# Decoder step: projection weights packed four tiles to a ring place, first weight sums ahead of the token factor, ScalarE's copies moved to their tiles

### What does this kernel compute?

```python
    x = x + (jax.nn.sigmoid(ga) * branch_a + jax.nn.sigmoid(gb) * branch_b) @ w_o   # 1024 x 1024
    h2 = _rmsnorm(x, norm_ffn)
    x = x + (jax.nn.silu(h2 @ w_ffn_gate) * (h2 @ w_ffn_up)) @ w_ffn_down           # 1024 x 2816, twice, and back
    h3 = _rmsnorm(x, norm_ple)
    x = x + jax.nn.sigmoid(h3 @ w_ple_gate) * (p_l @ w_ple_proj)                    # w_ple_proj: 256 x 1024
```

### Which lines change?

- `w_ple_proj` is loaded, rounded and lowered as two items of 2 x 512 columns ("ple", four tiles in each) instead of eight items of 2 x 128; `project` makes the eight tiles out of them, with a semaphore `pp_done` for tiles inside an item. The items of f = 1 therefore follow the first FFN tile's gate and up by four places: S1 and A11 take the place of gate 0, S2 and S4 that of up 0, A12 and S3 that of ple 0.
- VectorE makes the first weight sum S1 before the token factor, and the lower parts of S1, S2, S4 between the quadrants; the first tile's own `lead_out` moves to the end of this stretch. In the w_o tiles VectorE no longer lags its squares and lower parts by one tile.
- ScalarE's explicit `round_weights` calls are gone: what a place frees is rounded by `round_freed` at the tile that frees it (in `lead_gate`, `lead_up`, after pp tile 3 and at the end).
- For f = 1 the order is S1, A11, S2, S4, A12, S3.

```diff
@@ -91,7 +91,7 @@
     for j in range(DC):
         tiles += [w_in("gb", j + 1)] * (j + 1 < DC) + [square("att", j, "w_att_out", "o", HP)]
     tiles += [square("wo", j, "w_o", "m") for j in range(DC)]
-    pp = [square("pp", j, "w_ple_proj", "p", PD // P) for j in range(DC)]
+    pp = [("pp", j, []) for j in range(DC)]
     for f in range(LEAD):
         tiles += [square("gate", f, "w_ffn_gate", "h"), square("up", f, "w_ffn_up", "h")]
     tiles += pp
@@ -103,6 +103,7 @@
 
 TILES = plan_tiles()
 UNITS = [(t, k, u) for t, (_, _, us) in enumerate(TILES) for k, u in enumerate(us)]
+PACK = UC // (PD // P)
 FIRST = {}
 for _n, (_t, _k, _u) in enumerate(UNITS):
     FIRST.setdefault(TILES[_t][:2] if TILES[_t][0] != "down" else ("down", TILES[_t][1], _u[1] // FA), _n)
@@ -119,10 +120,10 @@
 
     out = []
     for f in range(f0, f0 + fn):
-        if f == f0:
-            out += [("A11", f), ("S1", f), ("A12", f), ("S2", f), ("S4", f), ("S3", f)]
-            if f > LEAD:
-                out[0:2] = [("S1", f), ("A11", f)]
+        if f == LEAD:
+            out += [("S1", f), ("A11", f), ("S2", f), ("S4", f), ("A12", f), ("S3", f)]
+        elif f == f0:
+            out += [("S1", f), ("A11", f), ("A12", f), ("S2", f), ("S4", f), ("S3", f)]
         elif f < f0 + fn - 1:
             out += [("A11", f), ("S1", f), ("A22", f - 1), ("S2", f), ("A12", f), ("S4", f), ("S3", f)]
         else:
@@ -134,13 +135,16 @@
 for _n, (_t, _k, _u) in enumerate(UNITS):
     if TILES[_t][:2] == ("down", 0):
         _f0, _fn = BLOCK_PARTS[_u[1] // FA]
+        if _f0 == LEAD:
+            ITEMS += [("ple", 0), ("ple", 1)]
+            LOADS += [("ple", 0), ("ple", 1)]
         ITEMS += part_products(_f0, _fn)
         LOADS += [(_w, _f) for _f in range(_f0, _f0 + _fn) for _w in ("gate", "up")]
     ITEMS.append(("unit", _n))
     LOADS.append(("unit", _n))
 ITEM = {_i: _k for _k, _i in enumerate(ITEMS)}
 LOAD = {_l: _k for _k, _l in enumerate(LOADS)}
-SPAN = [2 if _i[0] == "unit" else 1 for _i in ITEMS]
+SPAN = [2 if _i[0] in ("unit", "ple") else 1 for _i in ITEMS]
 HALF, IN_HALF = [], []
 for _k in range(len(ITEMS)):
     if SPAN[_k] == 2 and len(IN_HALF) % 2:
@@ -405,6 +409,7 @@
         bq_lo_pool, bq_lo_dve = sem("bq_lo_pool"), sem("bq_lo_dve")
         s_sum, s3_sum, s_lo = sem("s_sum"), sem("s3_sum"), sem("s_lo")
         v1_ok, p5_ok, u2_ok, silu_ok = sem("v1_ok"), sem("p5_ok"), sem("u2_ok"), sem("silu_ok")
+        pp_done = sem("pp_done")
         lead_sc, lead_si, lead_sq, lead_hm = sem("lead_sc"), sem("lead_si"), sem("lead_sq"), sem("lead_hm")
         c11_ok, c12_ok, c22_ok, c21_ok, hm_ok = sem("c11_ok"), sem("c12_ok"), sem("c22_ok"), sem("c21_ok"), sem("hm_ok")
         y_turned, y_half = sem("y_turned"), sems("y_half", 2)
@@ -470,8 +475,7 @@
             eng.wait_ge(w_loaded[load % RING], 16 * (load // RING + 1))
 
         raw_slot = dict(B11=1, T1=3, B21=5, T2=7, B22=9, B12=11, T3=11)
-        hi_order = (("B11", "T1", "B21", "T2", "B22", "T3", "T4") if LEAD == 1
-                    else ("B11", "T1", "B21", "B22", "T2", "T3", "T4"))
+        hi_order = ("B11", "T1", "B21", "T2", "B22", "T3", "T4")
 
         def raw_quad(b):
 
@@ -500,6 +504,17 @@
 
         def got_tile(eng, t):
             eng.wait_ge(w_used, ITEM[("unit", LAST_UNIT[t])] + 1)
+
+        def got_projected(eng, j):
+
+            if j % PACK == PACK - 1:
+                eng.wait_ge(w_used, ITEM[("ple", j // PACK)] + 1)
+            else:
+                eng.wait_ge(pp_done, (PACK - 1) * (j // PACK) + j % PACK + 1)
+
+        def packed(ap):
+
+            return ap.rearrange("p (c v) n -> p c (v n)", c=PD // P)
 
         def got_product(eng, kind, f):
             eng.wait_ge(w_used, ITEM[(kind, f)] + 1)
@@ -537,7 +552,7 @@
                 eng.wait_ge(xn_ok, c + 1)
 
 
-        U = {k: FIRST[(k, 0)] for k in ("iq", "ik", "q", "k", "v", "xr", "ga", "gb", "wo", "gate", "pp", "pg")}
+        U = {k: FIRST[(k, 0)] for k in ("iq", "ik", "q", "k", "v", "xr", "ga", "gb", "wo", "gate", "pg")}
         start_order = (TT, 0, 1, 2, 3)
 
         def columns(t):
@@ -560,20 +575,23 @@
                 kind, f = LOADS[k]
                 if kind == "unit":
                     _, _, (w, r0, rc, c0, cc, _, _) = UNITS[f]
+                elif kind == "ple":
+                    w, r0, rc, c0, cc = "w_ple_proj", 0, PD // P, P * PACK * f, P * PACK
                 else:
                     w, r0, rc, c0, cc = "w_ffn_" + kind, 0, DC, P * f, P
                 if k >= RING:
-                    kind, f = LOADS[k - RING]
-                    if kind == "unit":
-                        lo_ready(sp, ITEM[(kind, f)])
-                    elif kind == "gate":
+                    before, f = LOADS[k - RING]
+                    if before in ("unit", "ple"):
+                        lo_ready(sp, ITEM[(before, f)])
+                    elif before == "gate":
                         lo_ready(sp, ITEM[("A12", f)])
                         sp.wait_ge(s_sum, sums_before("S4", f) + 1)
                     else:
                         lo_ready(sp, ITEM[("A22", f)])
                         sp.wait_ge(s_sum, sums_before("S1", f) + 1)
                 src = a[w][0, P * r0:P * (r0 + rc), c0:c0 + cc].rearrange("(c p) n -> p c n", p=P)
-                sp.dma_start(wraw[:, k % RING, 0:rc, 0:cc], src).then_inc(w_loaded[k % RING], 16)
+                dst = packed(wraw[:, k % RING]) if kind == "ple" else wraw[:, k % RING, 0:rc, 0:cc]
+                sp.dma_start(dst, src).then_inc(w_loaded[k % RING], 16)
 
             def pages(dst, pool, b, got):
 
@@ -746,6 +764,10 @@
                     load = LOAD[(kind, f)]
                     act.wait_ge(w_loaded[load % RING], 16 * (load // RING + 1))
                     dst, src = operand_of(whi, k)[:, 0:rc, 0:cc], wraw[:, load % RING, 0:rc, 0:cc]
+                elif kind == "ple":
+                    load = LOAD[(kind, f)]
+                    act.wait_ge(w_loaded[load % RING], 16 * (load // RING + 1))
+                    dst, src = operand_of(whi, k), wraw[:, load % RING]
                 elif kind in ON_DVE:
                     act.wait_ge(s_sum, sums_before(kind, f) + 1)
                     dst, src = operand_of(whi, k), sum_bank(kind)
@@ -1160,7 +1182,7 @@
             def projected(j):
 
                 t = NTH[("pp", j, 0)]
-                got_tile(act, t)
+                got_projected(act, j)
                 read_tile(sc.copy(two(pp[:, j, :]), acc(t)), t)
 
             def quadrant_hi(b):
@@ -1193,32 +1215,27 @@
                 got_tile(act, NTH[("up", LEAD - 1, 0)])
                 sc.copy(f_up[:, f, :], hmul[f % 2][:]).then_inc(f_hi, 1)
 
-            pp0 = ITEM[("unit", U["pp"])]
             token_root(1)
             lead_gate(0)
             lead_silu(0)
             lead_up(0)
             quadrant_hi("B11")
-            for j in range(4):
-                projected(j)
-                round_freed(pp0 + j)
-                if j == 1:
-                    quadrant_hi("T1")
+            projected(0)
+            projected(1)
+            quadrant_hi("T1")
+            projected(2)
+            projected(3)
+            round_freed(ITEM[("ple", 0)])
+            projected(4)
             quadrant_hi("B21")
-            projected(4)
-            round_weights(ITEM[("A11", LEAD)])
             projected(5)
             quadrant_hi("T2")
-            round_weights(ITEM[("S1", LEAD)])
             projected(6)
-            round_weights(ITEM[("A12", LEAD)])
+            quadrant_hi("B22")
             projected(7)
-            quadrant_hi("B22")
             quadrant_hi("T3")
-            round_weights(ITEM[("S2", LEAD)])
             quadrant_hi("T4")
-            round_freed(pp0 + 6)
-            round_freed(pp0 + 7)
+            round_freed(ITEM[("ple", 1)])
             lead_upper(0)
 
             def product_copy(kind, f):
@@ -1762,12 +1779,8 @@
                 t = FIRST_TILE["wo"] + j
                 got_tile(dve, t)
                 read_tile(v.tensor_tensor(two(x[:, j, :]), two(x[:, j, :]), acc(t), ALU.add), t)
-                if j >= 1:
-                    add_square(0, j - 1)
-                    gained_lo(0, j - 1, R_FFN)
-            add_square(0, DC - 1)
-            gained_lo(0, DC - 1, R_FFN)
-            token_factor(1)
+                add_square(0, j)
+                gained_lo(0, j, R_FFN)
 
             def normed(c):
 
@@ -1830,29 +1843,29 @@
                     if ITEMS[later][0] == "S1" and ITEMS[later][1] in [f0 for f0, _ in BLOCK_PARTS]:
                         weight_sum(*ITEMS[later])
 
-            pp0 = ITEM[("unit", U["pp"])]
+            weight_sum("S1", LEAD)
+            token_factor(1)
             lead_scale(0)
             for c in range(HC):
                 ins = normed(c)
             ins.then_inc(hn_ok, 1)
             dve.wait_ge(hn_ok, 1)
             mixed(1, "B12", "B11")
+            sum_lower("S1", LEAD)
             for c in range(HC, DC):
                 ins = normed(c)
```

(51 more changed lines are left out.)

### What did one profiled run look like?

How to read it: one execution, slowest core, us unless ns; L and a number is a source line. 1 busy time by engine, 2 the same in 40 slices (tenths; PEclk the granted TensorE clock), 3 DMA queues, 4 the chain that set the end, 5 groups by cost and what they waited for, 6 DMA issues and landing times.

```text
span 1017.7 us, 19363 instructions
## 1 busy us (share of the span) xinstructions
PE 981.4 (96%) x7593; PEld 934.5 (92%) x7593; DVE 601.5 (59%) x972; ACT 490.7 (48%) x905; POOL 495.9 (49%) x359
## 2 busy tenths in 40 slices
PE   6999999899999999999999969999999999999997
PEld 4986899789999998989999959999999999999997
DVE  5126899588996454423366887731577414754586
ACT  5334233588995434433333655531455413554455
POOL 2423452156887454434353286663466634654440
PEclk9999999999999999999999979999999999999999
DMA  6633356543222342232361223342233431333302
GB/s 191 196 51 88 105 162 186 177 125 83 74 79 63 105 104 68 59 88 74 90 199 40 74 74 97 104 129 80 63 105 104 125 104 42 105 88 113 112 1 88
DMA packets 168635, 102.13 MB, mean 100 GB/s; under 512 B 12498, under 2 KB 160626, under 8 KB 168290
## 3 DMA queue, kind: packets, MB, share of 16 engines
q1 hardware_dynamic: 168546, 100.91, 35.1%
HBM read 93.26 MB, written 7.63 MB: 99 GB/s over the span
## 4 chain that ended last, share of the span: by engine, by line
PE 87%; DVE 6%; DMA 2%; ACT 2%; issue 1%; SPq 1%; POOL 0%; DVEq 0%; ACTq 0%; POOLq 0%
PE psD L2271 55%; PE psD L2314 21%; PE psX L2212 2%; PE psX L2508 1%; PE psX L2577 1%; PE held L2601 1%; PE held L2212 1%; PE psX L2395 1%; PE psD L2697 1%; DMA x<-x_saved 1%; DVE T_lo L1785 1%; DVE rawq L1775 1%; DMA wraw<-in_w_in 0%; DVE xn L1366 0%; DVE rawq L1780 0%
## 5 line engine op out<-in xcount | busy, mean ns | idle before, releaser
L2055 POOL TENSOR_TENSOR wlo<-wraw,whi 128x256 fp32r<-128x256 f32 (+3 forms) x229 | 373.8, 1644 | 400.3 <-ACT whi L758 399.9
L2271 PE MATMUL psD<-h_hi,whi 128*128 128x272 f32 (+1 forms) x1168 | 251.1, 296 | 0.6 <-POOL wlo L2055 0.5
L2271 PE MATMUL psD<-h_hi,wlo 128*128 128x272 f32 (+1 forms) x1168 | 243.0, 290 | 0.0
L2271 PE MATMUL psD<-h_lo,whi 128*128 128x272 f32 (+1 forms) x1168 | 242.4, 289 | 0.0
L758 ACT CAST whi<-wraw 128x1024 fp32r<-128x1024 f32 (+3 forms) x178 | 148.5, 835 | 112.4 <-PE psD L2271 88.0
L2271 PEld LDWEIGHTS psD<-h_hi,whi 128*128 128x128 f32 (+1 forms) x1168 | 184.7, 189 | 12.5 <-issue 9.5
L2271 PEld LDWEIGHTS psD<-h_lo,whi 128*128 128x128 f32 (+1 forms) x1168 | 184.3, 189 | 0.0
L2271 PEld LDWEIGHTS psD<-h_hi,wlo 128*128 128x128 f32 (+1 forms) x1168 | 183.7, 190 | 0.0
L2314 PE MATMUL psD<-T_hi,whi 128*128 128x272 f32 x336 | 98.5, 293 | 4.4 <-issue 4.3
L2314 PE MATMUL psD<-T_hi,wlo 128*128 128x272 f32 x336 | 98.0, 292 | 0.0
L2314 PE MATMUL psD<-T_lo,whi 128*128 128x272 f32 x336 | 97.6, 290 | 0.0
(11 more groups left out here) (333 smaller groups left out, 1799.6 us busy)
## 6 DMA issues: line engine op xcount, KB each, us to landing
wraw<-in_w_in SPq DMA_DIRECT2D x48, 512.0 KB, 4.4
wraw<-in_w_ffn_gate SPq DMA_DIRECT2D x22, 512.0 KB, 3.9
wraw<-in_w_ffn_up SPq DMA_DIRECT2D x22, 512.0 KB, 3.9
wraw<-in_w_ffn_down SPq DMA_DIRECT2D x16, 512.0 KB, 3.7
kpg<-in_cache_k SPq DMA_DIRECT2D x16, 256.0 KB, 3.0
wraw<-in_w_rnn_out SPq DMA_DIRECT2D x8, 512.0 KB, 4.6
wraw<-in_w_o SPq DMA_DIRECT2D x8, 512.0 KB, 6.4
wraw<-in_w_ple_gate SPq DMA_DIRECT2D x8, 512.0 KB, 3.7
```

Of the source, the lines that this page charges most:

```text
L2055: ins = g_.tensor_tensor(lo[:, r0:r1, 0:cc], raw[:, r0:r1, 0:cc], hi[:, r0:r1, 0:cc].bitcast(F32), ALU.subtract)
L2271: ins = te.matmul(psD[0:cc, b0 + half, 0:HT], w[:, c, 0:cc], m[:, k0 + c, HT * half:HT * (half + 1)], start=(part == 0 and c == 0 and w is ...
```

### How fast was the old version?

| | |
|---|---|
| median of 3 executions | 1018.2 us (1017.28 to 1019.97) |
| the profiled execution's own time | 1019.38 us, its span 1017.7 us |
| TensorE busy | 981.4 us, 96% of the span |
| VectorE, ScalarE, GpSimd busy | 59%, 48%, 49% |
| mean granted TensorE clock | 0.993 |
| first FFN tile's gate sum of squares ends, token factor starts | 565.8 us |
| first and last pp matmul start | 574.6 and 586.4 us |
| first and last matmul start of the f = 1 products A11 to S3 | 592.5 and 610.1 us |
| ScalarE's last table load before the products | 569.73 us, 1.28 us long |

### Faster or slower?

Slower: a run takes 1.1% more time than it did.

The changed kernel takes 1030.3 us (median of 5, 1025.95 to 1030.91) against 1018.2 us: ratio 1.0109, 95% interval 1.0091 to 1.0127, so 1% slower. Its profiled execution took 1030.34 us with a span of 1028.6 us, 10.9 us over the span before. A single profiled execution can lie some us off its kernel's median.

The account below looks back on a forecast made before the run. TensorE was taken to bound the kernel. The waits in the projections and before S2 were to end the products 5.1 us later; less clock loss and a leaner w_o stage made that 4.3, so 1022.5 us, range 1016 to 1026.

Parts of the forecast that it names:

- ScalarE is held by S4's sum and stops the projections for 7 us: Projections: ScalarE rounds S4 before B11 and the first pp copy; TensorE idles 7 us, half-clock restart costs 2.4 us more.
- ScalarE's copies of the products then wait for `lead_out`, and S2 has four products behind it where there were three: Before S2: `lead_upper` waits for `lead_out` until 605.5; S2 starts near 606.8 against 604.07, four products left, not three.
- The leaner w_o stage may give a little back: In the w_o stage: a small gain, part of why 4.3 us slower was taken instead of 5.1.
- S4's lower part and the next sum 1.3 us: VectorE's stretch before `lead_out`, after three lower quadrants: S4 and the next sum were to take 1.3 us.
- the six products A11 to S3 ending 5.1 us later: FFN products: 48 matmuls, half at half clock, were to end at 615.3 against 610.2, 5.1 us lost.
- less clock loss: TensorE's half-clock stretches: with less of this loss, only 1 us of the change's loss would be left.
- If ScalarE isn't held, most of 14 us is gained, 1007 us: Strongest opposite case: projections run through, products start at 587, most of 14 us gained, about 1007 us; faster had 0.14.
- the 14 us: Possible gain together from TensorE's gaps of 5.8 us before the first FFN product and 4.3 before S2, plus 4 of clock.

### Why was the prediction right in its direction and wrong in its size?

The forecast was 4.3 us slower, 1022.5 us, and at most 1026. The change made the kernel about 1.1% slower (medians 1018.2 and 1030.3 us, ratio 1.0109), mainly because ScalarE, which works strictly in order, now rounds the weight sum S4 right after copying the first FFN tile's up, and VectorE has that sum ready only some 7 us after the copy. With this rounding alone moved behind four projection tiles the kernel fell to a ratio of 1.0036 of the kernel before, 7.4 us less. The two other causes: VectorE's two multiplications of the first FFN tile (`lead_out`) at the end of its stretch (5.9 us when moved back alone) and the w_o stage without its lag of one tile (3.2 us when put back alone). The three together gave 12.7 us, all of the loss and a little more; they overlap, since alone they sum to 16.5. The mechanism forecast for the projections and S2 was right; what failed is the term for the w_o stage ahead of them, and one term for VectorE was too small.

Point by point:

- "ScalarE is held by S4's sum and stops the projections for 7 us": right. TensorE waited 6.85 us for ScalarE's first copy of a projection; the restart was at clock 0.50, and the projections took 21.9 us (forecast 21.4), where they had taken 12.2.
- "ScalarE's copies of the products then wait for `lead_out`, and S2 has four products behind it where there were three": right. ScalarE idled 6.49 us there, TensorE 9.33 us; the four products from S2 on took 8.65 us, forecast 8.5.
- "The leaner w_o stage may give a little back": this is the step that failed, with the wrong sign. Up to the first projection matmul the kernel had lost 4.5 us, counted from the first w_o tile. With no lag, VectorE waits for ScalarE's square of the first tile, and then adds up that square and makes the tile's lower part, before it reads the second tile's accumulator. TensorE waited 2.14 us for that read and then ran about 3.4 us at 1.2 GHz, another 1.7 us. The kernel before with the lag alone taken out had the same wait, 2.12 us, and its median rose by 2.7 us (ratio 1.0015). The wait comes when the lower part runs beside GpSimd's weights (2.9 us): in two profiled executions without the lag in which it ran alone (0.77 us) there was none.
- The packing adds 1 us more at the end of the stage: GpSimd's lower part of a packed item took 2.38 us there, where that of a small one took 0.74, and VectorE's last addition of squares began beside it and took 2.45 us instead of 0.72. TensorE waited 1.19 us for it (1.9 us with the lag back), where it had waited 0.23 before and not at all in the kernel before without the lag.
- The trace of before had the numbers for the missing lag: the third w_o tile already waited 0.55 us for the first one's read (addition at 524.23 us, the second one's right behind it), and VectorE then took until 532.7 us for the square and the lower part of the first. Put between the two reads, these would have held the second read beyond 531.1 us, where the fourth tile wants that accumulator, by some 2 us (an estimate from these rows):

```profile
525.00 0.52 PE L2271 MATMUL psD<-act_hi,whi 128*128 128x272 f32 x2 [0.55 <-DVE x L1764]
...
529.84 2.92 DVE L1739 SCALAR_TENSOR_TENSOR h_lo<-x,prmT,h_hi 128x544 fp32r<-128x544 f32 x1
```

- "S4's lower part and the next sum 1.3 us": too small by 2 us. The sum of the next S1 took 2.60 us, not 0.7, beside GpSimd; before, the same step had taken 0.97 us for the next S1 and 2.96 us for the first. With the 3.5 us from upstream this explains S2 at 612.5 where 606.8 was forecast.
- The sum: the forecast had the six products A11 to S3 ending 5.1 us later, the traces have 10.95. Of the difference 3.5 us are from ahead of the projections and 2.0 the next sum. The forecast then took off another 0.8 for less clock loss and the leaner stage, neither of which came, and the profiled execution of before was itself 1.2 us above its median.
- "If ScalarE isn't held, most of 14 us is gained, 1007 us": wrong as well. With the roundings of S2 and S4 moved behind projection tiles, `lead_out` early and the lag back, the kernel took 1017.4 us (ratio 0.9984), and with the copies of the products pulled forward too, 1019.1 us (0.9996). VectorE is then busy without a gap from the reciprocal of the token factor to the second sums of f = 2, and idle time taken away in front of S2 appeared in front of S3. So what stood against most of the 14 us was VectorE's chain, which this change reorders but doesn't shorten. Of its 36.8 us some 9 are the lengthening of its instructions beside GpSimd's (an estimate: the same shapes alone, 1.29, 0.69 and 0.73 us, against what they took). Whether fewer instructions or fewer meetings with GpSimd would give the 14 us wasn't tried.

VectorE's sums and differences of two SBUF operands take 1.3 us on 128 x 1088 alone and 1.7 to 3.6 us when GpSimd works beside them; where VectorE's last addition of squares started at 565.52 us, GpSimd's instruction ran to 567.39 and VectorE's to 567.97. The Trainium skill, page "SBUF — State Buffer", section "SBUF: two separate sides", says that the port pair which the two share is an exclusive lock, held for the whole instruction, and not a split of bandwidth; this trace agrees: the addition took 1.7 us longer than alone, and 1.9 us of GpSimd's instruction were left when it began.

What stays open: whether packing, the early S1 sum or the order S1 first are worth anything by themselves; of the packing only the cost of 1 us above is shown. Together, without the three harmful parts, they gave 0.16% (interval 0.04% to 0.27%); they weren't run apart.

### What carries over to other kernels?

Before a copy is moved to "the tile that frees its buffer", ask what else it waits for: on an engine that works in order, an instruction whose input comes late from another engine holds back every cheap copy written behind it, here the ones that free the accumulators. A lag of one tile between an engine's own step and the step that needs another engine's answer can be what keeps the accumulators free; take it out only where the trace shows slack in front of the next read. And where one engine is busy without a gap across a stage, moving waits of the others only moves the idle time: count its work first, with what it takes beside the engines that lengthen it, and not alone. And look whether the profiled execution is typical of its kernel: in two of these runs it was the fastest, and without a wait that the changed kernel's own trace had.

### What did the runs show of the hardware?

- Short gaps can cost more than their length. In the changed kernel TensorE idled 2.14 us in the w_o stage and, 0.9 us after the restart, ran at clock 0.50 for some 3.4 us. Gaps of 2.12 us (the kernel before without the lag), 2.28 us (all edits and the copies of products early) and 2.77 us (`lead_out` early) were followed the same way, 0.3 to 1.1 us after the restart. Behind gaps of 1.0 to 1.3 us in these kernels the clock stayed at 1.00. A gap of 1.9 us in front of the sum of squares went either way: in the kernel with all three edits clock 0.50 followed within 0.5 us, for some 3.4 us; with the lag alone back, and with the copies early, it stayed at 1.00. So the length of the gap alone doesn't decide. The windows of the changed kernel (us by us):

```profile
531.00:532.00 1.00, 0.00 (x0) 1.00 0.47 138
532.00:533.00 1.00, 0.95 (x7) 0.93 0.82 239
533.00:534.00 1.00, 1.00 (x6) 0.50 0.87 263
...
536.00:537.00 1.00, 1.00 (x9) 0.86 0.00 0
537.00:538.00 1.00, 1.00 (x10) 1.00 0.15 41
```

- One VectorE instruction, the sum of two 128 x 512 blocks into PSUM, took 0.69 us with GpSimd idle and 2.60 us beside it in the same kernel. The lower part of a 128 x 544 tile, with two of its inputs in SBUF, took 0.77 us alone and 2.89 us beside it.
